# The low parts of odd weight slots: from a GpSimd subtraction to an accumulating DMA

### What does this kernel compute?

```python
def conv_attention_mixer(h, w_in, w_out, ...):      # layer 0
    a, gate, q, k, v = split(h @ w_in)              # 2048 x 3328
    u = a * sigmoid(gate)
    u = causal_depthwise_conv(u, dw_w) + dw_b       # 31 taps
    u = silu(layer_norm(u, ln_g, ln_b))
    o = banded_sink_attention(q, k, v, sinks)
    return concat([u, o]) @ w_out                   # 2048 x 2048

def short_conv_mixer(h, w_in, conv_w, w_out):       # layer 1
    bg, cg, u = split(h @ w_in)                     # 2048 x 6144
    return (bg * causal_depthwise_conv(cg * u, conv_w)) @ w_out

def swiglu_ffn(h, w_gate, w_up, w_down):            # after each layer
    return (silu(h @ w_gate) * (h @ w_up)) @ w_down # 2048 x 5632, 5632 x 2048

x = x + conv_attention_mixer(rms_norm(x), ...);  x = x + swiglu_ffn(rms_norm(x), ...)
x = x + short_conv_mixer(rms_norm(x), ...);      x = x + swiglu_ffn(rms_norm(x), ...)
```

### Which lines change?

ScalarE writes for each odd slot, right behind the high part, its negative into `w_lo` as well; an accumulating DMA that GpSimd issues then adds `w_raw` onto it within SBUF. The reload of an odd `w_raw` slot and TensorE's use of an odd `w_lo` slot wait for that DMA. The hardware loops of all engines are written out in Python.

```diff
+        w_neg_ready = sem("w_neg_ready")
+        w_lo_added = [sem(f"w_lo_added{h}") for h in range(RING // 2)]
...
             def place_free(s, per=0, rep=0):
 
-                if s >= RING:
-                    sp.wait_ge(w_lo_odd if s % 2 else w_lo_even, (s - RING) // 2 + 1 + (per // 2) * rep)
+                if s >= RING and s % 2:
+                    sp.wait_ge(w_lo_added[s % RING // 2], 16 * ((s - RING) // RING + 1) + (16 * per // RING) * rep)
+                elif s >= RING:
+                    sp.wait_ge(w_lo_even, (s - RING) // 2 + 1 + (per // 2) * rep)
...
-                with sp.Fori(1, NF + 1) as n:
+                for n in range(1, NF + 1):
...
             def low(s, place):
 
-                pool.wait_ge(w_hi_ready, s + 1)
-                nc.gpsimd.tensor_tensor(w_lo[:, place, :, :], w_raw[:, place, :, :],
-                                        w_hi[:, place, :, :].bitcast(F32), ALU.subtract).then_inc(w_lo_odd, 1)
+                pool.wait_ge(w_neg_ready, (s + 1) // 2)
+                nc.gpsimd.dma_start(w_lo[:, place, :, :].bitcast(F32), w_raw[:, place, :, :],
+                                    accum_op=ALU.add).then_inc(w_lo_added[place // 2], 16)
...
+            def low_ready(s, per=0, rep=0):
+
+                if s % 2:
+                    pe.wait_ge(w_lo_added[s % RING // 2], 16 * (s // RING + 1) + (16 * per // RING) * rep)
+                else:
+                    pe.wait_ge(w_lo_even, s // 2 + 1 + (per // 2) * rep)
...
                     nc.scalar.activation(w_hi[:, r, :, :], w_raw[:, r, :, :], ACT.Copy).then_inc(w_hi_ready, 1)
+                    if r % 2:
+                        nc.scalar.activation(w_lo[:, r, :, :], w_raw[:, r, :, :], ACT.Copy,
+                                             scale=-1.0).then_inc(w_neg_ready, 1)
```

More of the change, by code:

```diff
@@ L328, in encoder_kernel @@
         w_lo_even = sem("w_lo_even")
-        w_lo_odd = sem("w_lo_odd")
+        w_neg_ready = sem("w_neg_ready")
+        w_lo_added = [sem(f"w_lo_added{h}") for h in range(RING // 2)]
         w_used = sem("w_used")
@@ L439, in _ @@
             s0 = JOB[("cg", 0)][0]
-            with sp.Fori(1, NJ + 1) as n:
+            for n in range(1, NJ + 1):
                 j = n - 1
@@ L484, in _ @@
                 add_taps(products_by(s - 2), products_by(s))
-            with pool.Fori(first_ffn // RING, SLOTS // RING) as i:
+            for i in range(first_ffn // RING, SLOTS // RING):
                 for r in range(1, RING, 2):
@@ L502, in slots @@
                     r = s % RING
-                    pe.wait_ge(w_lo_odd if s % 2 else w_lo_even, s // 2 + 1 + (per // 2) * rep)
+                    low_ready(s, per, rep)
                     for kk in range(SLOT_K):
@@ L522, in narrow @@
                     r = s % RING
-                    pe.wait_ge(w_lo_odd if s % 2 else w_lo_even, s // 2 + 1)
+                    low_ready(s)
                     for kk in range(HALF_K):
@@ L785, in ffn @@
                 slots(("up", layer, 0), 0, SD, xT_hi, xT_lo)
-                with pe.Fori(1, NF) as i:
+                for i in range(1, NF):
                     args = dict(per=2 * SD, rep=i, pair_per=1)
@@ L819, in _ @@
             slots(("bg", 0), 4, SD, xT_hi, xT_lo)
-            with pe.Fori(1, NJ) as j:
+            for j in range(1, NJ):
                 args = dict(per=3 * SD, rep=j, pair_per=1)
@@ L1124, in ffn @@
                 highs(s0 + SD + 3, s0 + 2 * SD + 4)
-                with act.Fori(1, NF) as i:
+                for i in range(1, NF):
                     highs(s0 + 4, s0 + 7, 2 * SD, i)
@@ L1178, in _ @@
             mixer_block(0, False)
-            with act.Fori(1, NJ) as j:
+            for j in range(1, NJ):
                 highs(s0 + 4, s0 + 7, 3 * SD, j)
@@ L1559, in ffn @@
                 multiply_pair(("up", layer, 0))
-                with dve.Fori(1, NF) as i:
+                for i in range(1, NF):
                     lows(s0 + 4, s0 + 7, 2 * SD, i)
@@ L1627, in _ @@
             mixer_block(0)
-            with dve.Fori(1, NJ) as j:
+            for j in range(1, NJ):
                 lows(s0 + 4, s0 + 7, 3 * SD, j)
```

### What did one profiled run look like?

One profiled execution on the slowest core, in us unless ns is written; L12 is line 12 of the kernel. 1 busy time (PEld: TensorE's weight loads), 2 busy tenths in 40 slices (PEclk: granted clock), 3 DMA queues, 4 the chain that ended last, 5 costly groups with the idle time before them and its releaser, 6 DMA issues.

```text
span 2149.2 us, 26716 instructions
## 1 busy us (share of the span) xinstructions
PE 2109.6 (98%) x9780; PEld 1757.2 (82%) x9780; DVE 828.8 (39%) x932; ACT 994.1 (46%) x1208; POOL 981.8 (46%) x471
## 2 busy tenths in 40 slices
PE   8999889999999999999999999999999999999999
PEld 6888678888888888888888888888888888888887
DVE  4786854323323322333243444442232232322221
ACT  6677555444444443444444444454444444443332
POOL 3676634444444444444344444444444444444443
PEclk9999999999999999999999999999999999999999
DMA  7543446666666665555566555566666666655554
GB/s 235 167 129 108 147 137 188 184 194 188 187 192 185 186 195 193 186 189 191 181 189 199 183 182 187 193 185 190 194 182 189 193 188 189 191 188 193 192 192 165
DMA packets 208930, 393.65 MB, mean 183 GB/s; under 512 B 12000, under 2 KB 22240, under 8 KB 208864
## 3 DMA queue, kind: packets, MB, share of 16 engines
q1 hardware_dynamic: 208576, 392.22, 58.3%
q10 hardware_dynamic: 288, 0.53, 0.1%
HBM read 390.60 MB, written 2.10 MB: 183 GB/s over the span
## 4 chain that ended last, share of the span: by engine, by line
PE 55%; issue 30%; POOL 9%; DVE 4%; ACT 2%; DMA 1%; POOLq 0%; DVEq 0%; SPq 0%; ACTq 0%
PE pair L510 18%; PE pair L512 18%; PE pair L511 18%; POOL w_lo L464 8%; PE tbank L546 1%; DVE pair L1319 1%; DVE w_lo L1216 1%; ACT w_hi L871 1%; POOL cv L477 1%; DMA w_raw<-in_w_in 1%; PE pair L530 0%; PE pair L531 0%; PE pair L532 0%; DVE xs L1290 0%; ACT products L960 0%
## 5 line engine op out<-in xcount | busy, mean ns | idle before, releaser
L464 POOL TENSOR_TENSOR w_lo<-w_raw,w_hi 128x1024 fp32r<-128x1024 f32 x370 | 899.4, 2431 | 1152.5 <-ACT w_hi L871 1152.5
L871 ACT ACTIVATE w_hi<-w_raw 128x1024 fp32r<-128x1024 f32 x740 | 782.0, 1060 | 932.6 <-PE pair L512 904.4
L1216 DVE TENSOR_TENSOR w_lo<-w_raw,w_hi 128x1024 fp32r<-128x1024 f32 x370 | 514.8, 1393 | 1203.0 <-ACT w_hi L871 1202.8
L510 PE MATMUL pair<-w_hi,xT_hi 128*128 128x512 f32 x1920 | 751.3, 391 | 1.8 <-DVE w_lo L1216 1.0
L512 PE MATMUL pair<-w_hi,xT_lo 128*128 128x512 f32 x1920 | 747.9, 390 | 0.0
L511 PE MATMUL pair<-w_lo,xT_hi 128*128 128x512 f32 x1920 | 747.8, 389 | 0.0
L510 PEld LDWEIGHTS pair<-w_hi,xT_hi 128*128 128x128 f32 x1920 | 360.8, 188 | 77.5 <-POOL w_lo L464 1.7
L512 PEld LDWEIGHTS pair<-w_hi,xT_lo 128*128 128x128 f32 x1920 | 360.7, 188 | 75.3
L511 PEld LDWEIGHTS pair<-w_lo,xT_hi 128*128 128x128 f32 x1920 | 361.0, 188 | 73.9
L510 PE MATMUL pair<-w_hi,yT_hi 128*128 128x512 f32 x704 | 274.3, 390 | 0.0
L512 PE MATMUL pair<-w_hi,yT_lo 128*128 128x512 f32 x704 | 273.9, 389 | 0.0
(11 more groups left out here) (132 smaller groups left out, 1116.4 us busy)
## 6 DMA issues: line engine op xcount, KB each, us to landing
w_raw<-in_w_gate SPq DMA_DIRECT2D x176, 512.0 KB, 4.3
w_raw<-in_w_up SPq DMA_DIRECT2D x176, 512.0 KB, 3.9
w_raw<-in_w_down SPq DMA_DIRECT2D x176, 512.0 KB, 4.2
w_raw<-in_sc_in SPq DMA_DIRECT2D x96, 512.0 KB, 4.4
w_raw<-in_w_in SPq DMA_DIRECT2D x52, 512.0 KB, 3.9
w_raw<-in_w_out SPq DMA_DIRECT2D x32, 512.0 KB, 3.7
w_raw<-in_sc_out SPq DMA_DIRECT2D x32, 512.0 KB, 4.3
xs<-in_x SPq DMA_DIRECT2D x4, 512.0 KB, 8.5
```

The costliest lines, as they stand in the source:

```text
L464: nc.gpsimd.tensor_tensor(w_lo[:, place, :, :], w_raw[:, place, :, :], w_hi[:, place, :, :].bitcast(F32), ALU.subtract).then_inc(w_lo_odd, 1)
L510: nc.tensor.matmul(o, hi[:, k, tok(t)], w_hi[:, r, kk, :], start=first, stop=False)
L871: nc.scalar.activation(w_hi[:, r, :, :], w_raw[:, r, :, :], ACT.Copy).then_inc(w_hi_ready, 1)
L1216: nc.vector.tensor_tensor(w_lo[:, r, :, :], w_raw[:, r, :, :], w_hi[:, r, :, :].bitcast(F32), ALU.subtract).then_inc(w_lo_even, 1)
```

### How long did it take before?

| | before |
|---|---|
| time, median of two executions | 2149.29 us |
| lowest and highest | 2148.41, 2150.17 us |
| span of the profiled execution | 2149.2 us |
| PE (matmul) busy | 2109.6 us, 98% |
| PEld (weight load) busy | 1757.2 us, 82% |
| ACT busy | 994.1 us, 46% |
| POOL busy | 981.8 us, 46% |
| DVE busy | 828.8 us, 39% |
| weight and input loads on the DMA queue q1 | 392.22 MB, 58.3% of 16 engines |
| granted TensorE clock | 9 or more tenths in all 40 slices |

### Did it help?

Slower: a run takes 20.0% more time than it did.

The changed kernel takes 2578.91 us, median of two executions (2575.84 to 2581.98), against 2149.29 us before: a ratio of 1.1995 with a 95% interval of 1.1957 to 1.2034. It is slower by a fifth.

The account below looks back on a forecast made before the run. TensorE was taken to bound the kernel before, and an odd place's loop with the accumulating DMA after: a turn of 12.7 us for 10.9, 17% longer, so 2149 + 365, about 2510 us, range 2190 to 2950 us.

Parts of the forecast that it names:

- TensorE bounds the kernel before, and nothing can be won: From about 200 us on TensorE is always busy, so dropping GpSimd's 2.43 us subtraction saves only idle time, under 1%.
- the 19 us that were counted: TensorE's idle time in the first 200 us, about 19 us, taken as all that the change could save.
- An odd place's loop of load, high part, negative and DMA has 10.9 us, so the DMA must land within 4.1 us; it will take 5.5 to 7, and a turn 12.3 to 13.8: Four-slot weight ring: 6.8 us plus the accumulating DMA exceeds the 10.9 us turn, making it 13 to 27% longer.
- The 0.4 us for waits and issue: In an odd place's chain: about 0.4 us added to load, high part and negative, making 6.8 us before the DMA.
- the likeliest case: A turn of the four-slot ring of about 12.7 us, 17% longer than 10.9 us.
- 17% of 2149 us, so about 2510 us: Whole kernel: the 17% longer ring turn adds 365 us to 2149 us; slower by over 2% had chance 0.83.
- That loop alone sets the turn: Odd places of the ring: load, high part, negative and DMA in sequence set the turn, about 12.7 us.
- The DMA engines get 0.90 to 1.20 of what there is: DMA engines: loads hold 0.60, accumulates add 0.30 at the same rate or 0.60 at half, so transfers wait on others.
- ScalarE's 392 us of negatives and the written-out loops don't matter: ScalarE gets 370 more operations, 392 us, yet stays below TensorE; written-out loops change little where TensorE doesn't idle.
- The other side: Strongest rival: DMA lands in about 4 us between loads, TensorE never waits, 2140 us; within 2% had chance 0.14.

### Why was the prediction right?

The main cause: TensorE and the reload of an odd slot now wait until an accumulating DMA of 512 KB has landed, 5.2 us in the median, where they waited for a subtraction of 2.43 us, and that DMA and the weight loads hold each other up on the same 16 DMA engines. With the rest of the change kept and GpSimd adding instead, the kernel took 2167.8 us and not 2578.9. The price goes up in three steps: a DMA of 32 KB with the same waits took 2204.8 us, a plain copy of 512 KB 2357.3 us, the accumulate 2578.9 us.

- *TensorE bounds the kernel before, and nothing can be won.* Right. It is busy for all of a 400 us stretch before, and for 353 us of it after. The start had more idle time to win than the 19 us that were counted, some 34 us up to 300 us, which is still under 2%. None of it came back: the first load of the feed-forward weights is issued at 337 us, 32 us later than before.
- *An odd place's loop of load, high part, negative and DMA has 10.9 us, so the DMA must land within 4.1 us; it will take 5.5 to 7, and a turn 12.3 to 13.8.* Right in kind. The DMA landed in 5.2 us in the median, between 4.5 and 9.3, a little better than the estimate. The 0.4 us for waits and issue had no row behind it; the chain of the changed kernel shows 0.3. The load was priced as before, at 4.3 us, but beside the accumulates it takes 5.3. With these two the reload's loop comes to some 13.0 us, where 12.7 was the likeliest case. Measured over the 165 turns from the first load of the feed-forward weights to the end, a turn took 13.6 us (2242 us), after 11.2 before (1844 us, with TensorE's other products in both). What lies between 13.0 and 13.6 was not split; turns in which TensorE's own wait closes the loop are in it, one of them of 16.1 us.
- *17% of 2149 us, so about 2510 us.* Near, in part by luck. The 17% was taken of the whole time. From the feed-forward weights on it gave 313 us, and the loss was 399; in the part before it gave 52 us, and the loss was 32.
- *That loop alone sets the turn.* This was too narrow, though the number came out. With the reload freed from waiting for the DMA the kernel still took 2553 us: TensorE's own wait (its use of the place 3.1 us, the passes 2.0, the DMA 8.0, about 13.5 us in all) closed in its place. With both waits gone, and the accumulates running beside the kernel one at a time, TensorE had its full pace and was done at 2180 us. Nearly as many accumulates went by in 400 us as in the changed kernel (53, and 57 there), so it is the waiting for the landing, not the traffic as such, that stops TensorE. That kernel ended at 2622 us only because it still had a backlog of accumulates to finish.
- *The DMA engines get 0.90 to 1.20 of what there is.* By their mean engine time, right: with both waits gone a turn wanted 12.0 us of all engines and had 10.9, 1.10 of what there is. The accumulate took 2.1 times the engine time of a plain copy of the same bytes. The Trainium skill, "Collectives: The Full Stack", section "The bandwidth ceiling: the fold count and why AG ≠ RS ≠ AR", says of a ring of four ranks that its reducing transfer reads two sources and so goes at half the rate of the copying one, and gives a measured ratio of 1.93. The 2.1 here is near it, for a transfer within one core's SBUF; that the second read is the reason no run here shows. The same skill, "DMA: Bandwidth & Descriptors", section "Issuing engines are not separate DMA queues", says that transfers from every queue share the same 16 engines; here the loads' landing went from 4.3 to 5.3 us when GpSimd's queue filled.
- *Capacity and waiting make the sum together.* From 1000 to 1400 us the changed kernel moved 60.60 MB of weights, 115.6 slots, so a turn took 13.8 us. Some 12.1 us of them are engine time (the loads' queue 44.6% and GpSimd's 42.9% of 400 us, over 28.9 turns). In the other 1.7 us the engines have nothing to move. The 12.1 us are no floor: in stretches of 2 to 4 us in which one queue alone moved data, loads went at 402 GB/s (1.30 us for a slot) and accumulates at 199 (2.63 us), and 4 x 1.30 + 2 x 2.63 is 10.5 us, just under the turn before. So whether the engines could have carried both at the old pace stays open, and a deeper ring was not tried.
- *ScalarE's 392 us of negatives and the written-out loops don't matter.* Right: 386 us measured, and 0.7% of time for both together with GpSimd adding. They were not run apart, but nearly all of it (14 us of 17) had come by the first load of the feed-forward weights, and the loops that were written out come behind it.
- *The other side: the DMA lands in about 4 us in the gaps and the time is 2140 us.* It never landed in under 4.5 us. A DMA of 32 KB took 3.7 us in the median and 4.4 in the middle of the kernel, about the 4.1 us that the loop leaves, and it already cost 2.5%.

### What carries over to other kernels?

Before an operation goes from an idle engine to a DMA, add up the engine time of all transfers for one turn of the ring, an accumulate at twice a copy, and compare it with the turn. Where the sum is near the turn, expect every transfer to land later. Then add up each loop that closes over the new landing time, with the loads at the landing time that they will have under that traffic. An engine off the critical path at 46% is no cost to be saved. When one wait is removed and the time stays, look for the transfer that grew by what was freed.

### What did the runs show of the hardware?

TensorE's clock fell after some of its waits. In the changed kernel, on TensorE (start us, length us, operation, idle before it):

```profile
1033.50 0.50 PE L520 MATMUL pair<-w_hi,yT_hi 128*128 128x512 f32 x1 [2.77 <-DMA w_lo<-w_raw]
1033.84 0.39 PE L521 MATMUL pair<-w_lo,yT_hi 128*128 128x512 f32 x1
1034.07 0.40 PE L522 MATMUL pair<-w_hi,yT_lo 128*128 128x512 f32 x1
1034.31 0.43 PE L520 MATMUL pair<-w_hi,yT_hi 128*128 128x512 f32 x1
1034.54 0.62 PE L521 MATMUL pair<-w_lo,yT_hi 128*128 128x512 f32 x1
1034.96 0.63 PE L522 MATMUL pair<-w_hi,yT_lo 128*128 128x512 f32 x1
1035.38 0.63 PE L520 MATMUL pair<-w_hi,yT_hi 128*128 128x512 f32 x1
1035.81 0.63 PE L521 MATMUL pair<-w_lo,yT_hi 128*128 128x512 f32 x1
...
1037.94 0.41 PE L520 MATMUL pair<-w_hi,yT_hi 128*128 128x512 f32 x1
```

After an idle time of 2.77 us the first matmuls still start every 0.23 us, as in a full stretch. Then, from 1034.54 to 1037.94, they start every 0.43 us, and the granted clock of that stretch was 0.51: the lower of the clock's two levels, 1.2 for 2.4 GHz. The twelve matmuls of this slot took 4.6 us, where the slot at 1062.82 in the run with the early reload, after a wait of 1.67 us, took 3.1 at a granted clock of 1.00. So part of what a wait costs comes behind it; how much of the whole loss this is was not tried. The mean granted clock was 0.968 over the changed kernel, 1.00 in a full stretch before, and 0.50 from 2200 us on in the run in which TensorE had nothing more to do.

Loads and accumulates often took turns on the DMA engines. The changed kernel in short windows (columns as above, with DMA share and GB/s last):

```profile
700.00:704.00 4.00, 4.00 (x19) 3.33 (x18) 0.00 (x0) 2.88 (x3) 0.57 (x1) 1.00 1.05 402
705.00:707.00 2.00, 1.68 (x8) 1.06 (x6) 0.34 (x1) 1.07 (x2) 0.64 (x1) 1.00 1.04 199
```

A share can pass 1, so it is no exact measure of the room left. In the first window only the loads' queue moved data, in the second only GpSimd's. From 708 to 710 us GpSimd's queue alone moved data too, 0.39 MB, though a load had been issued at 707.99.

An accumulating DMA took 861 ns of GpSimd's queue to issue, a plain one of the same bytes 533. With nothing beside it, in the tail of the run with unwaited accumulates, it landed in 4.5 us and held the engines for 2.8 (0.546 x 350 / 69). The plain copy held them for 1.41 us, with loads beside it, so the doubled price is the accumulate's own and not one of contention.

VectorE's subtraction of the even slots got faster without GpSimd at work, from 1393 to 1256 ns in the mean, and slower, 1959 ns, when GpSimd added right behind ScalarE's negative. Little of it was on the path: that subtraction has 1% of the last chain where GpSimd added.
